# A hybrid decoder step: the state scan's projection first, the key, value and query projections beside the scan, the memory keys behind attention

### What is the reference?

```
h = rmsnorm(x, norm_g[0])
z = h @ w_in                       # q 512 | k/v of three branches 768 | gates 24 | u 512
blocks = compress_blocks(kv_c)     # 32 rows each: weighted sum, then a projection
o_nsa  = gates * (compressed, selected, windowed attention of q)   # 8 heads, 2 kv heads
o_ssm  = S5(u)                     # a complex diagonal state per channel group, scanned over the 1024 tokens
x      = x + rmsnorm(concat(rmsnorm(o_nsa), rmsnorm(o_ssm)) @ w_out)
mkv    = rmsnorm(mem_prompt) @ xkv # keys and values of 256 memory tokens
x      = x + rmsnorm(cross_attn(x, mkv));  x = x + rmsnorm(swiglu(x))
```

### What does the change do?

The same work in another order. (a) x has nine buffers, all nine tiles are loaded at once and normalised first; the loads of the state parameters move to the front of ACT's list. (b) C, h0 and only the four u tiles follow; DVE's building of WT and CP is mixed with bringing in u. (c) SA and SB follow at once. (d) The kv loop, cproj and the four q tiles stand behind SB on PE; on DVE the part of the kv loop (`kv_rows`) is placed between the `advance` calls of the scan by a table KV_AT. (e) V comes next; the bias tables bt stand between its last eight units. (f) On POOL the hank loads stand ahead of the lines of the compressed cache, and the two first lines ahead of the state stores. (g) mn and mk stand behind attention and two glu tiles; ACT stores mkv and issues the load of the memory rows there. Many regions of the arena get other addresses. Only the core is shown:

```diff
+KV_AT = {4: 1, 8: 2, 13: 3, 18: 5, 22: 6, 26: 7}
...
-    order = ["par", ("n1", 0), ("n1", 1)]
-    for i in range(NT + 1):
-        order += [("kv", i)] + ([("n1", i + 2)] if i + 2 <= NT else []) + ([("kT", i - 1)] if i else [])
-    order += ["cproj", "C", "h0"]
-    order += [("in", m, c) for m in range(8) for c in range(2)]
+    order = ["par"] + [("n1", i) for i in range(NT + 1)] + ["C", "h0"]
+    order += [("in", m, c) for m in range(4, 8) for c in range(2)]
...
-    order += [("mn", i) for i in range(2)] + [("mk", c) for c in range(8)]
-    order += [("V", j) for j in range(NPAIR)]
+    for i in range(NT + 1):
+        order += [("kv", i)] + ([("kT", i - 1)] if i else [])
+    order += ["cproj"]
+    order += [("in", m, c) for m in range(4) for c in range(2)]
+    for j in range(NPAIR):
+        order += [("V", j)] + ([("bt", j - 8)] if j >= 8 else [])
...
@@ SP: weights @@
+                if it == first_q:
+                    sp.wait_ge(s5_built, 1)
+                    sp.wait_ge(u_moved, 1)
                     sp.dma_start(wkv, wi_[:, NH * HD:OFF_U].rearrange("(k p) n -> p k n", p=P)).then_inc(wkv_in, 16)
...
@@ POOL @@
+            full(pool, ("kv", NT))
+            for h in range(2):
+                bias_rows(h)
             pool.wait_ge(k_hi, 1)
             g.tensor_tensor(kL, kTd, kH, ALU.subtract).then_inc(k_lo, 1)
...
+            for h in range(2, NH):
+                full(pool, ("bt", h - 2))
+                bias_rows(h)
+            full(pool, ("bt", NH - 1))
+            full(pool, "st")
             past_line(0)
             for n in range(2):
                 weigh_line(n)
...
@@ ACT: behind attention @@
+            full(act, ("PV", n_at - 1))
+            act.dma_start(mrow, mem_prompt[0].rearrange("(i p) d -> p i d", p=P)).then_inc(mem_in, 16)
             for m in range(2):
                 glu_out(m)
+            act.wait_ge(mem_in, 16)
...
@@ DVE: in the scan @@
+            def kv_rows(i):
+                dve.wait_ge(kv_ready, i + 1)
+                own.step(v.tensor_copy(vkeep[:, i] ..., kvst[:, i % 2, 256:768] ...))
+                if i >= 2:
+                    full(dve, ("kT", i - 2))
+                tt(cprod[:, i % 2], kvst[:, i % 2, 0:256], posP).then_inc(prod_ready, 1)
...
+            kv_rows(0)
             for n in range(1, 16):
                 advance(Hm[:, :, n], Hm[:, :, n - 1], 0, 16)
+                if n in KV_AT:
+                    kv_rows(KV_AT[n])
             for m in range(1, 16):
                 advance(Hm[:, m:m + 1, 15], Hm[:, m - 1:m, 15], 1, 1)
+            kv_rows(4)
             for n in range(15):
                 advance(Hm[:, 1:16, n], Hm[:, 0:15, 15], 2 + n, 15)
+                if 16 + n in KV_AT:
+                    kv_rows(KV_AT[16 + n])
```

More of the change, by code:

```diff
@@ L157, in psum_plan @@
     order += [("glu", m, c) for m in range(2) for c in range(2)]
+    order += [("mn", i) for i in range(2)] + [("mk", c) for c in range(8)]
     order += [("wT", b) for b in range(DB)] + ["wS", "wP", "wO"]
@@ L764, in _ @@
                 ins.then_inc(filled, 1)
+                if j >= 8:
+                    h = j - 8
+                    pe.wait_ge(hank_in[h % 2], 16 * (h // 2 + 1))
+                    s = open_(("bt", h))
+                    for c in range(2):
+                        ins = mm(s[:, c * 512:(c + 1) * 512], flip[:, :], hank[:, h % 2, c * 512:(c + 1) * 512])
+                    ins.then_inc(filled, 1)
             pe.wait_ge(hs_ready, 1)
@@ L1440, in _ @@
-            for part, src in enumerate((state_ssm_re, state_ssm_im)):
-                act.dma_start(h0row[0:DB, part], src[0].rearrange("b g p -> b (g p)")).then_inc(c_in, 16)
-            full(act, "C")
-            for half in range(2):
-                for part in range(2):
-                    s = slot("C")[0:HD, part * 512:part * 512 + 512]\
-                        .rearrange("p (q g i) -> p q g i", g=2, i=16)[:, :, half]
-                    ins = f(cc[64 * half:64 * half + 64, part], s)
-                    free(ins, "C") if half and part else own.step(ins)
@@ L1465, in _ @@
-            for m in range(8):
-                if m >= 6:
-                    act.wait_ge(uT_ready, m - 5)
-                dense_out("in", m, qT[:, m] if m < 4 else uTm[:, m % 2])
-            def s5_out(j):
-                key = ("SA", j)
-                full(act, key)
-                if j >= 2:
-                    full(act, ("SB", j - 2))
-                s = slot(key)
-                own.step(f(Wm[j % 2].rearrange("p a c -> p (a c)"), s[:, 0:256]))
-                for l in range(L4):
-                    ins = f(Tm[j % 2][32 * l:32 * l + 32, 32 * l:P], s[32 * l:32 * l + 32, 512 + 32 * l:640])
-                    free(ins, key) if l == L4 - 1 else own.step(ins)
@@ L1512, in _ @@
             act.sem_inc(states_staged, 1)
-            for h in range(NH):
-                full(act, ("bt", h))
-                free(f(BT[:, h], slot(("bt", h))), ("bt", h))
             def softmax_rows(n, src_ready, stat, x, s, scale=SC):
@@ L2224, in _ @@
                     compressed_branch(key)
+            for i in range(2):
+                dve.wait_ge(mem_stat, i + 1)
+                own.then(v.reciprocal(st[:, 32 + i:33 + i], st[:, 16 + i:17 + i]))
+                v.tensor_scalar(mrow[:, i], mrow[:, i], st[:, 32 + i:33 + i], None, ALU.mult).then_inc(mem_norm, 1)
+            for i in range(2):
+                full(dve, ("mn", i))
+                free(tt(memT[:, :, i * P:(i + 1) * P], slot(("mn", i)).rearrange("p (k t) -> p k t", k=KD),
+                        bcast(cols[:, 56:64], [P, KD, P])), ("mn", i))
             far_bias = V64[:, 0:1]
```

378 lines of the change are left out of this document (188 added, 190 removed).

### Where does the old version spend its time?

How to read it: one execution, slowest core, us unless ns; L and a number is a source line. 1 busy time by engine, 2 the same in 40 slices (tenths; PEclk the granted TensorE clock), 3 DMA queues, 4 the chain that set the end, 5 groups by cost and what they waited for, 6 DMA issues and landing times.

```text
span 2539.1 us, 28544 instructions
## 1 busy us (share of the span) xinstructions
PE 2047.5 (81%) x11440; PEld 1761.0 (69%) x11440; DVE 1094.1 (43%) x2407; ACT 625.6 (25%) x1240; POOL 288.6 (11%) x268
## 2 busy tenths in 40 slices
PE   5989880555667788985779688967999999999994
PEld 3646570234556777863569557757999999999993
DVE  3152489947888764520150601253313222223225
ACT  3410310042233345422131411342111111111112
POOL 2100003025454410023000000000000000000000
PEclk9989985675567788887679797978999999999997
DMA  3211111023222200169013012011111111111101
GB/s 117 77 26 42 34 50 58 6 96 107 84 95 88 84 17 1 34 180 209 26 33 101 25 59 74 17 42 36 51 39 48 53 39 53 42 46 54 34 26 75
DMA packets 122546, 151.18 MB, mean 60 GB/s; under 512 B 13488, under 2 KB 104792, under 8 KB 116368
## 3 DMA queue, kind: packets, MB, share of 16 engines
q0 software_dynamic: 17392, 81.67, 10.6%
q1 hardware_dynamic: 95200, 59.91, 8.1%
q10 hardware_dynamic: 9824, 7.78, 1.0%
HBM read 137.03 MB, written 12.31 MB: 59 GB/s over the span
## 4 chain that ended last, share of the span: by engine, by line
PE 44%; DVE 5%; issue 1%; DMA 1%; ACT 1%; POOL 0%; DVEq 0%; POOLq 0%; ACTq 0%
PE PS L612 42%; PE PS L616 2%; DVE A L2339 1%; DVE A L1771 1%; ACT A L1351 1%; DMA A<-in_cache_mem_kv 1%; DMA A<-new_selected_row 1%; DVE hL L1771 0%; DVE hRaw L1771 0%; DVE A L2350 0%; DVE A L2313 0%; DVE mA L1771 0%; DMA A<-in_norm_g 0%; DVE mS L2315 0%; DVE A L2291 0%
## 5 line engine op out<-in xcount | busy, mean ns | idle before, releaser
L612 PE MATMUL PS<-A 128*128 128x64 f32 (+15 forms) x3728 | 757.0, 365 | 135.9 <-DVEq L2022 95.2
L612 PEld LDWEIGHTS PS<-A 128*128 128x128 f32 (+3 forms) x3728 | 568.0, 212 | 321.6 <-DVEq L2022 95.4
L616 PE MATMUL PS<-ident,A 128*128 128x128 f32 (+9 forms) x1528 | 289.4, 342 | 282.7 <-DVE st L2182 87.3
L616 PEld LDWEIGHTS PS<-ident,A 128*128 128x128 f32 (+9 forms) x1528 | 222.1, 172 | 333.1 <-issue 116.6
L1351 ACT ACTIVATE A<-PS 128x256 f32<-128x256 f32 (+15 forms) x404 | 229.6, 585 | 694.3 <-PE PS L612 419.9
L1771 DVE TENSOR_TENSOR A<-A 128x512 f32<-128x512 f32 (+9 forms) x373 | 256.2, 691 | 13.7 <-POOL A L1249 5.0
L612 PE MATMUL PS<-hH,wL 128*128 128x344 f32 x1056 | 224.4, 321 | 2.9 <-issue 2.9
L612 PE MATMUL PS<-hL,wH 128*128 128x344 f32 x1056 | 224.3, 321 | 0.0
L612 PE MATMUL PS<-hH,wH 128*128 128x344 f32 x1056 | 223.7, 320 | 0.0
L612 PEld LDWEIGHTS PS<-hH,wL 128*128 128x128 f32 x1056 | 177.4, 189 | 4.1 <-issue 4.1
L612 PEld LDWEIGHTS PS<-hL,wH 128*128 128x128 f32 x1056 | 177.7, 189 | 0.0
(11 more groups left out here) (266 smaller groups left out, 2074.4 us busy)
## 6 DMA issues: line engine op xcount, KB each, us to landing
wRaw<-in_ffn_wi SPq DMA_DIRECT2D x44, 512.0 KB, 3.8
wRaw<-in_ffn_wo SPq DMA_DIRECT2D x28, 384.0 KB, 3.1
out<-A POOLq DMA_DIRECT2D x16, 512.0 KB, 3.0
A<-in_cache_mem_kv POOLq DMA_DIRECT2D x16, 512.0 KB, 5.5
A<-in_x_prompt SPq DMA_DIRECT2D x8, 512.0 KB, 3.9
A<-in_w_in SPq DMA_DIRECT2D x8, 512.0 KB, 4.0
A<-in_xkv SPq DMA_DIRECT2D x8, 512.0 KB, 3.9
A<-bias_by_distance POOLq DMA_DIRECT2D x8, 512.0 KB, 4.0
```

The source lines that it names most:

```text
L612: return nc.tensor.matmul(out, lhsT=lhsT, rhs=rhs, start=start, stop=stop, skip_group_check=True)
L616: return nc.tensor.transpose(out, in_, ident[b:b + n, b:b + n])
```

### How fast was the old version?

| | |
|---|---|
| median of three runs | 2542.88 us |
| span of the profiled execution | 2539.1 us |
| PE busy | 2047.5 us (81%) |
| DVE busy | 1094.1 us (43%) |
| ACT busy | 625.6 us (25%) |
| POOL busy | 288.6 us (11%) |
| mean granted clock of PE | 0.846 of full |

### Faster or slower?

Change in run time: -2.2%.

The changed kernel takes 2487.29 us (median of 4 runs, 2479.86 to 2491.62) beside 2543.89 us of the kernel before: a ratio of 0.9777, interval 0.976 to 0.9795. That is 57 us faster; forecast were 76, with a time of 2467. The profiled execution has a span of 2483.8 us beside 2539.1, so the difference to explain there is 55.3.

What follows compares the result with a forecast made beforehand. Before attention the kernel was bound by PE alone, then DVE alone, with V waiting 95.2 us for the scan. Attention 111.2 us earlier, 34.8 lost behind it: -76.4, 2542.88 to 2467; own range 2450 to 2482, stated 2450 to 2496.

Steps and rivals of the forecast that it cites:

- The front: Start to SA: six loads 4.27 us, nine normalises, building and u tiles; SA begins about 143.5 instead of 282.4.
- The slow transposes: Normalising in the front: steps taken at 4.14 us, eight transposes 1.96 each; the quick pace would save 7.4 us.
- SA and SB, and the scan: Behind the front: SA and SB unchanged at 51.5 us; scan about 114 us, short products about 0.7 us each.
- PE becomes the bound: Beside the scan: scan ends at 310.5, 50 us ahead of PE; V's 95.2 us wait turns into work.
- The waits in the kv loop: PE beside the scan: 5 us given for waits such as tile 4's key transposes waiting for `kv_rows(4)`.
- The lock-step rival: kv loop tied to the scan through ACT's two buffers: 21 us more, 2488; chance 0.11.
- kL beside V costs nothing: POOL's kL beside DVE's V: price 0 of at most 8.8 us; products with two operands in A stretched, one in PSUM not.
- POOL's row in front of attention: Between V and attention: two lines 22.8 us, stores 2.0, far 2.0, nothing hiding the 22.8; attention starts at 433.4.
- Attention unchanged: Attention: same instructions, 542 us, granted clock 0.71.
- The rival of the lower clock: Attention at a lower granted clock: whole gain gone at 0.60, 2638 us at 0.50; chance 0.07.
- mn and mk: Behind attention: mean squares 4.1 us, mn and mk 36.0, less 6.07 of cover; 34.8 us lost on PE.
- The rival of late memory rows: Behind attention: memory rows land late behind other loads, so mn starts later; 2477 or 2487 us, chance 0.08.

Runs made afterwards that it cites:

- experiment 1: Changed kernel with ACT's six loads of state parameters issued behind its nine mean squares instead of ahead of them; 2471.29 us, 0.9717.
- experiment 2: Changed kernel with the six loads kept at the front and x tiles 2 to 8 and the weights held back until they land; 2471.01 us, one run.
- experiment 4: Changed kernel with 86 more DVE products at the end of the scan, values unchanged; 2498.33 us, one run.
- experiment 5: Changed kernel with `kv_rows(4)` behind the fifth of the fifteen single-column scan steps instead of behind all; 2478.39 us, one run.
- experiment 3: Changed kernel with state stores and far ahead of the two first weighed lines on POOL; 2478.04 us, 0.9745.
- experiments 7 and 8: 7: experiment 3 with DVE's sums from attention's eighth unit instead of second, 2475.65 us; 8: also the two first lines weighed in one sixteenth of their columns, 2470.39 us.
- experiments 9 and 10: 9: changed kernel plus loads, far, later sums, rows, memory keys between gathers, 2435.45 us; 10: also first mk weights only after window rows are transposed, 2431.74 us.

### Why the prediction came out as it did

- **The front: wrong in one term.** "ACT now issues six loads before its first mean square: 4.27 us" was mis-sized: it cost 16.6 us (experiment 1), four times as much. The duration came from a place where nothing large ran beside these loads; in the new place 4 MB of x do (experiment 2). So SA began at 155.36, just beyond the 155 that the prediction had named as a sign of being wrong. Everything else of the front came out: eight normalise steps of 4.14 us from 39.50 to 72.6, and SA 115.9 us after the first transposes where 116.5 were forecast. The slow transposes were the right choice: all eight groups take 1.97 us, with pauses of 2.18 us between them. The Trainium skill ("TensorE: Matmul & The Clock Gate", Part 1: The HAM clock gate) has sustained activity release the half clock; by that rule nine tiles in a row might have gone at the quick pace. They did not, and since the granted clock from 39.50 to 72.64 is printed as 1.00, the trace does not show whether the clock is the cause.
- **SA and SB, and the scan: right.** 51.5 us, and 113.6 us from 206.9 to 320.5 (114 forecast). Without POOL beside it the scan runs at the pace of the earlier trace rows (692 and 1223 ns).
- **PE becomes the bound: right**, shown by experiment 4. The slack of DVE is 57.5 us, where 50 were forecast.
- **The waits in the kv loop: right in place, short in size.** 5 us were given for `kv_rows(4)`; the wait is 5.09, and the pause slows the matmuls behind it too. From SB to the q tiles it is 111.9 us, 3.6 more. Then 1.9 more in the q tiles and 1.7 in V. The lock-step rival, which gave 21 us, is there in small: with `kv_rows(4)` moved, 6.2 us come back (experiment 5).
- **kL beside V costs nothing: right.** V's sums beside it take as long as after it (mean 632 ns in the 8.8 us beside kL, 616 in the 8.8 after). Experiment 4 shows the other case of the prediction: a product with two operands and neither in PSUM lasted for the whole of kL, 8.89 us. "At most one such input" does not cover every operation, though: in the changed kernel a TENSOR_SCALAR with one input (cst<-cst, 128x8, at 504.55) took 4.00 us beside a weighing, where others of 128x8 took 0.17.
- **POOL's row in front of attention: right in place and size** (27.2 us of DVE's wait, 27.4 forecast). "Nothing hides the 22.8 us" was right, but it is not what an undoing gives back: moved behind far, two lines cost attention 10 us of the 22 (experiment 3), and with the later sums 7.5, of which some 6 are two products that each last until the end of a weighing (experiments 7 and 8).
- **Attention unchanged: right**, 542 us at 0.72 in place of 0.71. The rival of the lower clock did not come.
- **mn and mk: right**, 35.6 us lost, 34.8 forecast. The rival of late memory rows did not come either: PE waits 4.41 us for mn, ACT's mean squares and no more.

Of the 21 us between the forecast and the measured difference 11.9 are the six loads, 3.6 the kv loop, 4.1 q, V and what follows to attention, 1.5 attention, mk and the rest.

The time of 2487 lies above the forecast's own range, 2450 to 2482, and within the stated one, 2450 to 2496, only because that was drawn wider for two rivals, lock-step (2488) and late memory rows (2477 to 2487). That it falls on their numbers is chance: lock-step is worth 6 us here and not 21, the memory rows cost nothing beyond the mean squares, and the largest part of the miss is a term that neither of them has.

### What carries over to other kernels?

A DMA's issue takes time of the engine that issues it, and for some loads this time depends on what the DMA engines carry at that moment (six loads 4.2 us or 16.7, eight others 3.7 or 3.9): when loads move to another place in the list, take the price of the issue from a stretch with the same traffic, and keep loads like these, with short rows, off the front of an engine that has work to release. When work is moved beside other work, look for the engine that becomes the bound and for its own pauses; a pause of 5 us also cost in the matmuls right behind it. When work of POOL moves, look at what DVE does beside it then: sums with an operand in PSUM kept their pace beside kL, and a product with none lasted until its end. And work taken out of one engine's wait is best put into another wait of the same engine: the memory keys cost 36 us where PE had nothing to wait for, and 14 where it waited for rows.

### What was not expected of the hardware?

- Issuing one load of 128 KB in rows of 16 numbers took 6.53 us, and the next load 6.75, while x and weights were in flight (395 GB/s in all in the first stretch, 260 in the second); 1.01 and 1.26 us with most of x and the weights held back. Eight loads of 16 KB beside the same traffic, at 402 GB/s, took 3.93 us to issue, and 3.70 at 91 GB/s.
- After a pause of PE of 5.09 us the next 32 matmuls took 12.79 us instead of 10.89, at a granted clock of 0.82 in that stretch; after one of 2.15 us they took 10.89 at 1.00.
- A DVE product of 0.28 us with no operand in PSUM took 8.89 us beside a POOL product of 8.89 (experiment 4), and another 4.70 beside one of 4.52 (experiment 7).
- Attention, whose code is the same in experiments 9 and 10, took 566.9 and 573.4 us with glu, at the same granted clock of 0.70 and nearly the same busy times (PE 439.5 and 438.1, DVE 388.7 and 390.4). What makes the 6 us is open, and with runs of one kernel 18 us apart (2424.88 to 2442.51) it is as large as some of the steps above.
